# Rotary halves of the queries kept as 128 score rows, with the rotary key stored twice

## The edit

QH and KH grow from 96 to 128 rows. For each head one VectorE multiplication over 64 rows takes both rotary parts from PSUM to QH, rows 64 to 95 and 96 to 127; their sum is left to the score product. The rotary key is therefore needed in rows 64 to 95 and again in 96 to 127 of KH: one more VectorE addition per pass (in `gates`) makes the second copy in KR, and ScalarE's copy to all heads covers 64 rows. The semaphores of the old additions go away, and the waits on them are dropped or name the key's counter.

```diff
--- before.py
+++ after.py
@@ -171,8 +171,8 @@
         QN_hi = take("QN_hi", [P, 3, S], F32R)
         QN_lo = take("QN_lo", [P, 3, S], F32R)
         heads_at = pos
-        QH = take("QH", [QK, HEADS, S])
-        KH = take("KH", [QK, HEADS, S])
+        QH = take("QH", [P, HEADS, S])
+        KH = take("KH", [P, HEADS, S])
         V = take("V", [P, S // P, HEADS * DV])
         spare = pos
         KR = take("KR", [P, S])
@@ -291,7 +291,7 @@
         tile_free = [sem("tile_free0"), sem("tile_free1")]
         conv_step, silu_ready, gates_open = sem("conv_step"), sem("silu_ready"), sem("z_silu_ready")
         krope_parts, krope_ready = sem("krope_parts"), sem("krope_ready")
-        qrope_parts, qrope_ready, qnope_ready = sem("qrope_parts"), sem("qrope_ready"), sem("qnope_ready")
+        qnope_ready = sem("qnope_ready")
         sc_ready, max_ready, bias_ready, exp_ready, rsum_ready, prob_ready = (
             sem("scores_ready"), sem("max_ready"), sem("bias_ready"), sem("exp_ready"), sem("rsum_ready"),
             sem("prob_ready"))
@@ -441,7 +441,7 @@
 
                 load_pair(0, B_OUT, W_OUT, w_out, BW)
 
-                e.wait_ge(qrope_ready, it * HEADS + HEADS)
+                e.wait_ge(krope_parts, it * 4 + 4)
                 for d in range(2):
                     for h in range(2):
                         rows = slice(h * CH + d * HALF, h * CH + (d + 1) * HALF)
@@ -681,10 +681,10 @@
                     if h % PAIRS == PAIRS - 1:
                         split_w(B_KV + h // PAIRS, h // PAIRS, S, None)
 
-                e.wait_ge(krope_parts, it * 3 + 3)
+                e.wait_ge(krope_parts, it * 4 + 4)
                 wait_all_stored(e, it)
                 alone(e)
-                e.activation(KH[64:96, :, :], KR[64:96, :].unsqueeze(1).to_broadcast([ROPE, HEADS, S]), ACT.Copy)\
+                e.activation(KH[64:128, :, :], KR[64:128, :].unsqueeze(1).to_broadcast([2 * ROPE, HEADS, S]), ACT.Copy)\
                     .then_inc(krope_ready, 1)
                 for i in range(PAIRS):
                     wait_tile_out(e, it, PT_Z + i)
@@ -1064,7 +1064,9 @@
                     e.tensor_tensor(r0, PRJ[64:96, PT_MISC, :], c("rope", slice(64, 96)), ALU.mult).then_inc(krope_parts, 1)
                     e.tensor_tensor(r1, PRJ[96:128, PT_MISC, :], c("rope", slice(96, 128)), ALU.mult)\
                         .then_inc(krope_parts, 1)
-                    e.wait_ge(krope_parts, it * 3 + 2)
+                    e.wait_ge(krope_parts, it * 4 + 2)
+                    e.tensor_tensor(KR[96:128, :], r0, r1, ALU.add).then_inc(krope_parts, 1)
+                    e.wait_ge(krope_parts, it * 4 + 3)
                     e.tensor_tensor(r0, r0, r1, ALU.add).then_inc(krope_parts, 1)
                     e.wait_ge(gate_step, it * 5 + 3)
                     e.tensor_scalar(G[32:48, :], G[32:48, :], 1.0, None, ALU.add).then_inc(decay_step, 1)
@@ -1123,21 +1125,14 @@
                         prep(t - PREP_AT)
 
 
-                r0, r1 = sq[64:96, 0, :], sq[64:96, 1, :]
                 for h in range(HEADS):
                     t = T_Q + h
-                    pb = bank[t % 2]
                     e.wait_ge(tile_ready, t0 + (t + 1))
-                    if h:
-                        e.wait_ge(qrope_ready, it * HEADS + h)
-                    e.tensor_tensor(r0, pb[64:96, :], c("rope", slice(64, 96)), ALU.mult).then_inc(qrope_parts, 1)
-                    e.tensor_tensor(r1, pb[96:128, :], c("rope", slice(96, 128)), ALU.mult).then_inc(tile_free[t % 2], 1)
-                    e.wait_ge(qrope_parts, it * HEADS + (h + 1))
-                    wait_tile_out(e, it, t)
                     if h == 0:
                         e.wait_ge(beta_stored, it * 16 + 16)
                         alone(e)
-                    e.tensor_tensor(QH[64:96, h, :], r0, r1, ALU.add).then_inc(qrope_ready, 1)
+                    e.tensor_tensor(QH[64:128, h, :], bank[t % 2][64:128, :], c("rope", slice(64, 128)), ALU.mult)\
+                        .then_inc(tile_free[t % 2], 1)
                 wait_all_stored(e, it)
                 alone(e)
                 for h in range(HEADS):
```

## What the kernel has to compute

```python
def apply_rope(x, cos, sin):
...
    return jnp.concatenate([x1 * c - x2 * s, x2 * c + x1 * s], axis=-1)

def mla_mixer(q_lat, kv_lat, k_rope, q_norm, w_q_up, kv_norm, w_kv_up, cos, sin):
    B, S, _ = q_lat.shape
    q = (rms_norm(q_lat, q_norm) @ w_q_up).reshape(B, S, MLA_HEADS, MLA_NOPE + MLA_ROPE)
    q = jnp.concatenate([q[..., :MLA_NOPE], apply_rope(q[..., MLA_NOPE:], cos, sin)], axis=-1)
    kv = (rms_norm(kv_lat, kv_norm) @ w_kv_up).reshape(B, S, MLA_HEADS, MLA_NOPE + MLA_V)
    k_nope, v = kv[..., :MLA_NOPE], kv[..., MLA_NOPE:]
    k_pe = apply_rope(k_rope[:, :, None, :], cos, sin)
    k = jnp.concatenate([k_nope, jnp.broadcast_to(k_pe, (B, S, MLA_HEADS, MLA_ROPE))], axis=-1)
...
        s = jnp.einsum('bqhd,bkhd->bhqk', q_blk, k).astype(jnp.float32) * scale
```

## The kernel as it stood

| what | value |
|---|---|
| time, median of 3 runs | 3437.92 us (3435.01 to 3440.07) |
| the profiled execution | 3434.36 us, span 3432.5 us |
| TensorE matmul busy | 3042.6 us (89%) |
| VectorE busy | 1132.7 us (33%) |
| ScalarE busy | 1114.4 us (32%) |
| GpSimd busy | 1347.8 us (39%) |
| 196.6 to 214.3 us of the span: TensorE, VectorE busy | 12.84, 16.08 us of 17.70 |
| 214.3 to 226.3 us: TensorE, VectorE, ScalarE busy | 9.88, 8.02, 10.65 us of 12.00 |

### One profiled run, no edit

One profiled execution on the slowest core, in us unless ns is written; L12 is line 12 of the kernel. 1 busy time (PEld: TensorE's weight loads), 2 busy tenths in 40 slices (PEclk: granted clock), 3 DMA queues, 4 the chain that ended last, 5 costly groups with the idle time before them and its releaser, 6 DMA issues.

```text
span 3432.5 us, 55792 instructions
## 1 busy us (share of the span) xinstructions
PE 3042.6 (89%) x21176; PEld 2289.2 (67%) x21176; DVE 1132.7 (33%) x1904; ACT 1114.4 (32%) x1661; POOL 1347.8 (39%) x844
## 2 busy tenths in 40 slices
PE   5976789999997778999999668999999967889997
PEld 3742668887783266887777237688787724768875
DVE  3567430001357651000136754100014674410001
ACT  3443223223344322233244332322324432233322
POOL 3410435554440044555534013455453302355543
PEclk8997889999998788999999879999999987999999
DMA  3330212232232111223224021222232402122223
GB/s 108 100 74 23 54 50 89 95 96 84 86 105 49 37 40 60 93 98 94 87 85 115 21 47 37 74 98 93 85 98 81 117 1 51 51 74 98 98 85 99
DMA packets 211847, 259.87 MB, mean 76 GB/s; under 512 B 142848, under 2 KB 151040, under 8 KB 211136
## 3 DMA queue, kind: packets, MB, share of 16 engines
q1 hardware_dynamic: 210608, 255.01, 24.6%
q10 hardware_dynamic: 1040, 2.10, 0.2%
HBM read 229.67 MB, written 27.39 MB: 75 GB/s over the span
## 4 chain that ended last, share of the span: by engine, by line
PE 34%; issue 34%; POOL 18%; DVE 12%; POOLq 1%; ACT 1%; DMA 1%; DVEq 0%; SPq 0%; ACTq 0%
POOL Wlo L879 13%; PE bank L1396 5%; PE bank L1397 5%; PE bank L1398 5%; PE bank L1604 4%; POOL A_lo L884 3%; PE bank L1575 3%; DVE stat L1159 2%; DVE prod L1198 1%; DVE XS L1201 1%; PE bank L1591 1%; PE bank L1651 1%; PE bank L1679 1%; PE bank L1698 1%; PE bank L1666 1%
## 5 line engine op out<-in xcount | busy, mean ns | idle before, releaser
L879 POOL TENSOR_TENSOR Wlo<-Wraw,Whi 128x1024 fp32r<-128x1024 f32 (+2 forms) x400 | 931.7, 2330 | 1158.0 <-ACT Whi L543 1157.5
L1396 PE MATMUL bank<-H_hi,Whi 128*128 128x512 f32 x2304 | 931.2, 404 | 56.1 <-POOL H_lo L884 31.1
L1397 PE MATMUL bank<-H_lo,Whi 128*128 128x512 f32 x2304 | 907.5, 394 | 0.0
L1398 PE MATMUL bank<-H_hi,Wlo 128*128 128x512 f32 x2304 | 907.4, 394 | 0.0
L543 ACT ACTIVATE Whi<-Wraw 128x1024 fp32r<-128x1024 f32 (+2 forms) x400 | 412.8, 1033 | 1301.6 <-PE bank L1398 1288.1
L1396 PEld LDWEIGHTS bank<-H_hi,Whi 128*128 128x128 f32 x2304 | 438.5, 190 | 175.2 <-POOL H_lo L884 48.8
L1397 PEld LDWEIGHTS bank<-H_lo,Whi 128*128 128x128 f32 x2304 | 439.0, 191 | 97.1 <-issue 9.5
L1398 PEld LDWEIGHTS bank<-H_hi,Wlo 128*128 128x128 f32 x2304 | 438.6, 190 | 93.7
L1345 DVE TENSOR_TENSOR tmp<-SG,bank 128x512 f32<-128x512 f32 x88 | 60.6, 688 | 893.7 <-PE bank L1398 893.7
L1396 PE MATMUL bank<-A_hi,Whi 128*128 128x512 f32 x704 | 279.3, 397 | 1.8 <-POOL Wlo L879 0.8
L1398 PE MATMUL bank<-A_hi,Wlo 128*128 128x512 f32 x704 | 275.7, 392 | 0.0
(11 more groups left out here) (168 smaller groups left out, 3393.3 us busy)
## 6 DMA issues: line engine op xcount, KB each, us to landing
Wraw<-w_gu SPq DMA_DIRECT2D x176, 512.0 KB, 3.2
Wraw<-w_in SPq DMA_DIRECT2D x80, 512.0 KB, 3.2
Wraw<-w_down SPq DMA_DIRECT2D x64, 448.0 KB, 3.3
Wraw<-w_out SPq DMA_DIRECT2D x32, 512.0 KB, 3.3
Wraw<-w_down SPq DMA_DIRECT2D x32, 512.0 KB, 3.5
nd<-NA SPq DMA_DIRECT2D x32, 256.0 KB, 2.9
ad<-NA SPq DMA_DIRECT2D x32, 256.0 KB, 3.2
AT<-ad SPq DMA_DIRECT2D x64, 128.0 KB, 2.5
```

Source lines behind the costliest of these rows:

```text
L879: e.tensor_tensor(Wlo[:, slot, 0:width], Wraw[:, slot, 0:width], Whi[:, slot, 0:width].bitcast(F32), ALU.subtract).then_inc(w_lo, 1)
L1396: e.matmul(out_, w[0], a[0], start=first, stop=False)
L1397: e.matmul(out_, w[0], a[1], start=False, stop=False)
L1398: return e.matmul(out_, w[1], a[0], start=False, stop=last)
```

## Timing with the edit

Faster: a run takes 0.83% less time than it did.

The changed kernel takes 3408.87 us (median of 4 runs, 3407.0 to 3409.44) against 3436.56 us for the kernel before in the same comparison: 27.7 us less, ratio 0.9917 with a 95% interval of 0.99 to 0.9934. The profiled executions have spans of 3406.4 and 3432.5 us, 26.1 us apart.

The account below looks back on a forecast made before the run. VectorE was taken to bound the query stage, then TensorE, with ScalarE limiting the scores' gain to 5.95 us per pass; four passes give 24 us, 3437.9 - 24 = 3414 us, range 3402 to 3426.

Parts of the forecast that it names:

- VectorE bounds the query stage at 2.29 us per head; afterwards TensorE does, at 1.45 us: Query stage: three chained VectorE rotary operations per head set 2.29 us; with one of 0.7 us, TensorE's 1.45 us bounds.
- An operation over 64 partitions costs what one over 32 does: Query stage: the remaining VectorE operation, 64 partitions instead of 32, should cost no more, about 0.7 us.
- ScalarE then holds the scores back, so 5.95 us per pass arrive and not 8: Before the scores: ScalarE, busy 8.42 us from its rotary copy, delays emptying value banks; scores start 5.95 us earlier per pass.
- the 8: Start of the scores: the gain per pass in us that was expected without ScalarE holding them back.
- Four equal passes, 24 us: Whole loop: four passes at 5.95 us each give 24 us, 3437.9 - 24 = 3414 us.
- Everything after the scores only moves along: Stages behind the start of the scores: they follow the scores and move along with the 5.95 us per pass.
- The extra key addition is off the chain: Input stage: the added VectorE addition for the key's second copy is off the chain of waits.
- Strongest way to the other side: the taller product costs clock in attention: Attention: taller score product or denser queries cut clock 0.80 to 0.70, about 9 us per pass, 3450 us; slower given 0.03.

## Review

### Why the prediction was nearly right

The forecast was 3414 us, 24 less than before; measured were 3408.87, 27.7 less. The main cause of the measured 27.7 us is that two of VectorE's three rotary operations per head left the chain of the query stage. From the first query copy to the scores the four passes of the loop took 113.6 us before and 87.6 after, 26.0 us less. With two operations per head put back into the changed kernel, and the 128-row layout and the doubled key kept, the stretch took 111.9 us, and the kernel 3428.7 us against 3434.1 for the kernel before; the changed kernel took 3408.9. By the ratios to the kernel before, the two operations are 22 us of the kernel's time. The other changes of the changed kernel nearly cancel, and that was luck and not foreseen: attention gave 6.3 us more, while the input projection (2.9), the state loop (2.4) and the start of the kernel (1.5) took as much.

- *VectorE bounds the query stage at 2.29 us per head; afterwards TensorE does, at 1.45 us.* Right: 16.03 us from head 0 to head 7 became 9.36, or 1.34 per head, and TensorE's idle time ahead of query and key tiles fell from 27.4 to 2.2 us over the four passes. From the third head on the heads follow each other every 1.37 us. TensorE's cost was estimated from 12 matmuls with the first, slower one among them, so a little under 0.1 us per head too high.
- *An operation over 64 partitions costs what one over 32 does.* Right: 695 ns against 689 and 696. The page "VectorE: DVE Perf Modes" of the Trainium skill, section "Why `tensor_reduce` can't reduce along partition axis", bears on it: VectorE streams along the free dimension, each of the 128 partition lanes an independent pipeline. The trace agrees, with these three durations.
- *ScalarE then holds the scores back, so 5.95 us per pass arrive and not 8.* Right, and the step that mattered most. ScalarE needed the same 8.42 us from the rotary copy to the end of the second table load; TensorE waited 1.7 us for the first value copy. With the two table loads gone the wait went too, and the scores came 1.7 us earlier in the second pass. In the first pass the stretch to the scores was then 7.8 us shorter than in the kernel before, which bears out the 8. The page "ScalarE: Activation LUTs" of the Trainium skill, section "What ACT_TABLE_LOAD costs", gives 2.66 us for a switch of sets, a drain included. Here each load took 1.28 us and the next activation followed within 0.02; without both loads ScalarE's stretch from the rotary copy to the point where it is free for the value copies was 2.6 us shorter, half of the page's figure for two. The measurement decides.
- *Four equal passes, 24 us.* The size was a little off. The passes gained 5.4, 7.2, 6.1 and 7.3 us. The sum was taken from the first pass, whose key and value stage had the full clock before; in the second the granted clock there was 0.84 (about 2.4 GHz for most of it, 1.2 for the rest), and the stage took 10.07 us instead of 8.93. After the change that stage had full clock in the second pass (1.00) but 0.93 in the first, and took 11.00 and 11.74 us.
- *Everything after the scores only moves along.* True of the sum, not of the parts. Attention became 6.3 us shorter and the state loop 2.4 longer. With the score product cut to 96 rows, attention was 7.9 us longer and the state loop 6.9 shorter than in the changed kernel, and the kernel's 3408.1 us cannot be told from 3408.9.
- *The extra key addition is off the chain.* This step failed. The chain of waits of the input stage runs through the VectorE work that it is part of. First pass, before

```profile
51.65 0.70 DVE PRJ L1054
...
55.81 0.70 DVE sq L1065
56.71 0.53 issue
57.25 0.43 DVE G L1070
...
62.19 0.74 DVE PRJ L1044
```

and after the change, where line 1068 is the added operation:

```profile
53.15 0.70 DVE PRJ L1054
...
57.30 0.70 DVE sq L1065
58.03 0.70 DVE KR L1068
58.92 0.54 issue
59.46 0.43 DVE G L1072
...
64.40 0.74 DVE PRJ L1044
```

The first convolution (line 1044) comes 11.25 us after the copy ahead of it instead of 10.54. It is 10.54 in every pass of the kernel before, and 11.25 or 11.26 in every pass of the changed kernel and of the four variants of it that were measured. Four times 0.71 is 2.8 us, and the input projections of the four passes together grew by 2.9, from 587.4 to 590.3. Single passes differ by more (145.2 to 147.9 before), and moving the addition elsewhere was not tried, so what it costs the kernel is read from the chain alone.

- *Strongest way to the other side: the taller product costs clock in attention.* It went the other way. Attention was granted 0.84 instead of 0.80 in the second pass, and the height is what did it: 0.79 with 96 rows in the score product and the rest of the changed kernel kept. Against that kernel the gain was given back in the next stage, at 0.86 against 0.90. Its price, 9 us per pass from 67 us of matmul, was too small in any case: 67.07 us is TensorE's busy time from 226.3 to 330 us alone, and the whole attention stage has 95.5 in the second pass, which by the same sum would give about 14.

### What to carry to other kernels

When an operation leaves a chain, walk on to the engine that comes next and the one after it: the first of the two VectorE operations was worth 19.7 us, the second 4.6, and ScalarE then kept 7.6 us of what was freed. Look for the small work that such a change adds in another stage: here one more 0.7 us addition, thought to be off the chain, lay on the chain of the input stage. Judge a change of a few microseconds by its stage in the trace and not by the kernel's time alone, since the granted clock of a later stage moved by as much.

### What was not expected of the hardware

The height of a matmul (96 or 128 rows, the same 512 columns and the same 595 ns) changed the TensorE clock that was granted: 0.79 against 0.84 over the attention of the second pass, and 0.90 against 0.86 in the stage behind it. The other traces agree on attention: in all eight passes with 96 rows (the kernel before, and the changed one with 96 rows) it was granted 0.79 to 0.80, in all sixteen passes of the four kernels with 128 rows 0.82 to 0.86. The values of the scores are not the reason, since the kernel before computes the same scores as the changed one. Over the whole kernel the four executions of the changed kernel with 96 rows had clocks of 0.935 to 0.941, those with 128 rows 0.943 to 0.944. How the height does it stays open.

Kernels with the same attention work were granted different clocks as well. With one 32-row operation per head more, or with the gates' table loads gone, attention took 539.4 and 539.5 us in four passes instead of 546.9, at 0.85 in the second pass. Both kernels multiply 128 rows, and their attention stages hold the same work. Nothing of it was given back in the state loop (292.3 and 291.7 us against 292.9). That the clock is the difference is read from its value; why more is granted there stays open.
